# A recurrent trunk step on eight cores: the merge bias moves from TensorE to VectorE, the transposes to burst heads, three places are added to the row ring

**Profile.** One profiled execution on the slowest core, in us unless ns is written; L12 is line 12 of the kernel. 1 busy time (PEld: TensorE's weight loads), 2 busy tenths in 40 slices (PEclk: granted clock), 3 DMA queues, 4 the chain that ended last, 5 costly groups with the idle time before them and its releaser, 6 DMA issues.

```text
span 485.5 us, 5119 instructions; the slowest of 8 cores (476.3 to 485.5 us)
## 1 busy us (share of the span) xinstructions
PE 443.1 (91%) x1796; PEld 237.4 (49%) x1796; DVE 235.2 (48%) x365; ACT 188.5 (39%) x256; POOL 27.5 (6%) x60
## 2 busy tenths in 40 slices
PE   6789999999999999999999999999999996794750
PEld 2546373565565654646556464737374732231210
DVE  2643254443564643544646553638162758622225
ACT  3530247016263535361736263436154356110000
POOL 0010101010000000000010000010000000010002
PEclk9999999999999999999999999999999998797995
DMA  7999999669889869798998989898889999999932
GB/s 187 330 343 314 334 337 341 211 212 310 250 294 265 309 216 279 239 318 254 305 311 254 312 280 288 286 319 268 242 257 303 340 340 331 309 334 270 340 123 47
DMA packets 39923, 135.99 MB, mean 280 GB/s; under 512 B 4739, under 2 KB 7539, under 8 KB 39570
## 3 DMA queue, kind: packets, MB, share of 16 engines
q1 hardware_dynamic: 36610, 130.56, 84.0%
q10 hardware_dynamic: 2944, 3.35, 2.3%
q0 software_dynamic: 336, 1.67, 1.4%
HBM read 134.95 MB, written 0.62 MB: 279 GB/s over the span
## 4 chain that ended last, share of the span: by engine, by line
PE 76%; DMA 13%; DVE 4%; SPq 2%; ACT 2%; issue 1%; POOL 0%; DVEq 0%; ACTq 0%
PE ps L579 28%; PE ps L515 12%; PE ps L516 12%; PE ps L517 12%; DMA sb_all_raw<-row_w 10%; PE ps L574 6%; DMA sb_all_raw<-ub_w 3%; PE ps L535 2%; PE ps L528 1%; PE ps L527 1%; PE ps L529 1%; SPq L470 1%; DVE sb_long_z L1053 1%; DVE sb_long_z L1052 1%; PE ps L591 1%
## 5 line engine op out<-in xcount | busy, mean ns | idle before, releaser
L515 PE MATMUL ps<-sb_long_x_s,sb_long_hi 128*128 128x512 f32 x256 | 104.5, 408 | 8.0 <-DVE sb_long_x_s L806 6.0
L579 PE MATMUL ps<-sb_all_raw,sb_long_x_own 128*64 128x512 f32 x448 | 107.6, 597 | 0.0
L517 PE MATMUL ps<-sb_long_x_s,sb_long_lo 128*128 128x512 f32 x256 | 101.2, 395 | 0.0
L516 PE MATMUL ps<-sb_long_x_s,sb_long_hi 128*128 128x512 f32 x256 | 101.2, 395 | 0.0
L806 DVE TENSOR_TENSOR sb_long_lo<-sb_all_raw,sb_long_hi 128x1024 fp32r<-128x1024 f32 x32 | 39.1, 1223 | 76.6 <-ACT sb_long_hi L657 76.5
L515 PEld LDWEIGHTS ps<-sb_long_x_s,sb_long_hi 128*128 128x128 f32 x256 | 48.1, 188 | 32.6 <-issue 9.5
L579 PEld LDWEIGHTS ps<-sb_all_raw,sb_long_x_own 128*64 128x64 f32 x448 | 32.2, 136 | 64.6 <-issue 64.2
L719 ACT ACTIVATE sb_long_low<-ps 64x512 f32<-64x512 f32 x30 | 17.8, 594 | 114.9 <-PE ps L579 114.8
L958 DVE TENSOR_TENSOR sb_long_val<-ps,sb_long_low 64x512 f32<-64x512 f32 x26 | 17.7, 682 | 81.3 <-ACT sb_long_low L719 81.3
L657 ACT ACTIVATE sb_long_hi<-sb_all_raw 128x1024 fp32r<-128x1024 f32 x32 | 33.9, 1060 | 56.5 <-DMA sb_all_raw<-ub_w 56.1
L517 PEld LDWEIGHTS ps<-sb_long_x_s,sb_long_lo 128*128 128x128 f32 x256 | 48.1, 188 | 11.6
(11 more groups left out here) (107 smaller groups left out, 431.5 us busy)
## 6 DMA issues: line engine op xcount, KB each, us to landing
sb_all_raw<-row_w SPq DMA_DIRECT2D x184, 512.0 KB, 9.0
sb_all_raw<-ub_w SPq DMA_DIRECT2D x32, 512.0 KB, 10.3
sb_long_tail_raw<-row_w SPq DMA_DIRECT2D x24, 512.0 KB, 18.6
sb_all_raw<-long_x_hist SPq DMA_DIRECT2D x8, 432.0 KB, 10.8
sb_long_small_raw<-lru_w ACTq DMA_DIRECT2D x16, 128.0 KB, 6.8
sb_long_pool_w<-pool_w ACTq DMA_DIRECT2D x1, 1024.0 KB, 11.2
sb_long_x_own<-long_x_own SPq DMA_DIRECT2D x4, 160.0 KB, 9.5
sb_long_z<-long_x_rows POOLq DMA_DIRECT2D x1, 512.0 KB, 9.3
```

What stands on the lines that cost most here:

```text
L515: pe.matmul(out, hi, b.x_s[:, k, 0:r.u], start=k == 0, stop=False)
L516: pe.matmul(out, hi, b.x_s[:, k, r.u:], start=False, stop=False)
L517: ins = pe.matmul(out, lo, b.x_s[:, k, 0:r.u], start=False, stop=k == DT - 1)
L579: ins = pe.matmul(out, x, w, start=begin, stop=end)
```

**Starting point.**

- median of 3 runs: 489.86 us
- the profiled execution: 487.43 us
- its slowest core (core 2, `long`): span 485.5 us
- the other `long` cores: 479.6 to 485.3 us
- core 7 (`short`): 476.3 us
- TensorE, core 2: 443.1 us busy, 91% of the span
- VectorE, ScalarE, core 2: 235.2 and 188.5 us busy
- DMA, core 2: 135.99 MB, mean 280 GB/s

**Computes.**

```python
u_a, gate_a, u_b, gate_b, m_a, m_b = jnp.split(proj, cuts, axis=-1)
# u_a: pooled over windows 2, 4, 8, 16, minus u_a, times pool_w, times silu(gate_a)  -> y_a
# u_b: causal convolution of 4 taps, two 128-blocked gate matmuls, a linear recurrence
#      over all positions, times silu(gate_b)                                        -> y_b
g_a = jax.nn.sigmoid(m_a + b_merge[0])
g_b = jax.nn.sigmoid(m_b + b_merge[1])
merged = g_a * (y_a @ w_proj_a) + g_b * (y_b @ w_proj_b)
y = layernorm(2 ** 0.25 * x + merged @ w_out) * ln_g + ln_b
```

**Change tried.**

1. TensorE's bias matmul goes. SyncE's queue loads the panel's 512 values to all 128 partitions (256 KB) behind block 6 of each merge unit, into one of two places; from the third load on it first waits until VectorE has done the unit two before. In `long` VectorE makes `low` from the lower half plus the bias, which ScalarE did without it; in `short` the bank's copy becomes an addition.
2. In `long`, turns of the main part come only at the head of a burst, with a lag of 8 steps.
3. `dynamic_dma_scratch_size=4096`, and the row ring goes from 14 to 17 places in `long` and from 12 to 15 in `short`.
4. In `short` the four `x_own` parts are converted ahead of all splits.

```diff
-USE, LAG, LAST_LAG = 3, 10, 4
+USE, LAG, EDGE_LAG, LAST_LAG = 3, 10, 8, 4
...
                 if tick >= 0 and t % every == every - 1:
+                    if self.at_edges:
+                        self.turn_due()
                     for _ in range((tick + 1) * blocks // ticks - done):
                         self.row()
...
-LONG = Role("long", SEQ - OWN, HIST + 1, 0, True, False, (), 0, 14, 12, UB_TICKS)
-SHORT = Role("short", 0, 0, 8, False, True, ON_X, 7, 12, 3, UB_TICKS // 2)
+LONG = Role("long", SEQ - OWN, HIST + 1, 0, True, False, (), 0, 17, 12, UB_TICKS)
+SHORT = Role("short", 0, 0, 8, False, True, ON_X, 7, 15, 3, UB_TICKS // 2)
...
-            ("pick", [8, 8, r.tok], F32), ("bias", [8, PANEL], F32),
+            ("bias", [P, 2, PANEL], F32),
...
             sp.dma_start(raw, io["row_w"][row_offset(*which)]).then_inc(landed[plan.raw[j]], 16)
+            kind, p, h = which
+            if kind in ("m_a", "m_b") and h == BIAS_WITH:
+                m = p + (PANELS if kind == "m_b" else 0)
+                if m >= 2:
+                    sp.wait_ge(s.row_val, plan.merge_units[m - 2] + 1)
+                sp.dma_start(b.bias[:, m % 2, :], io["b_merge"][m].partition_broadcast(P)).then_inc(s.bias_landed, 16)
...
-    def merge_bias(u, kind, p):
-        if kind in ("m_a", "m_b"):
-            pe.wait_ge(s.bias_landed, 32)
-            pe.matmul(ps[0:tok, BANK_ROW[u % 2], :], b.pick[:, p + (PANELS if kind == "m_b" else 0), :], b.bias[:, :], start=False, stop=False)
...
     def sum_(u):
-        if not r.halves or plan.units[u][0] == "u_a":
+        if not r.halves or plan.units[u][0] in ("u_a", "m_a", "m_b"):
             return
...
+        if kind in ("m_a", "m_b"):
+            m = plan.merge_units.index(u)
+            dve.wait_ge(s.bias_landed, 16 * (m + 1))
+            dve.wait_ge(s.block_used, plan.done[j])
+            if r.halves:
+                dve.wait_ge(s.row_val, u)
+                dve.tensor_tensor(b.low[:, :], ps[OWN:P, BANK_ROW[u % 2], :], b.bias[OWN:P, m % 2, :], ALU.add).then_inc(s.row_low, 1)
+                dve.wait_ge(s.row_low, plan.lows[u])
+                dve.tensor_tensor(b.val[:, u % 2, :], src, b.low[:, :], ALU.add).then_inc(s.row_val, 1)
+            else:
+                dve.tensor_tensor(b.val[:, u % 2, :], src, b.bias[0:tok, m % 2, :], ALU.add).then_inc(s.row_val, 1)
+            return
...
-    own_steps = [plan.at["u_b", 0, part] for part in range(OWN_PARTS)]
+    for part in range(0 if r.older else OWN_PARTS):
+        x_own(part)
...
-    nc = bacc.Bacc("TRN2", target_bir_lowering=False, num_devices=1)
+    nc = bacc.Bacc("TRN2", target_bir_lowering=False, num_devices=1, dynamic_dma_scratch_size=4096)
```

More of the change, by code:

```diff
@@ L101, in __init__ @@
         self.steps, self.blocks, self.units, self.turns = [], [], [], []
-        self.mixing, self.mix_in = None, {}
+        self.mixing, self.mix_in, self.at_edges = None, {}, self.r.halves
         self.at, self.due, self.todo, self.tick_end = {}, [], [], []
@@ L123, in __init__ @@
                 self.tick_end.append(len(self.steps) - 1)
+        self.at_edges = False
         for unit in LAST:
@@ L146, in step, with turn_due @@
                 d[0] -= 1
-            while self.due and self.due[0][0] <= 0:
-                turn = self.due.pop(0)[1]
-                self.at["turn", *turn] = len(self.turns)
-                self.turns.append(turn)
-                self.steps.append(("turn", *turn))
+            if not self.at_edges:
+                self.turn_due()
+    def turn_due(self):
+        while self.due and self.due[0][0] <= 0:
+            turn = self.due.pop(0)[1]
+            self.at["turn", *turn] = len(self.turns)
+            self.turns.append(turn)
+            self.steps.append(("turn", *turn))
     def block(self, b):
@@ L180, in row @@
                     self.step(("mix", self.mixing[1]))
-                    self.due.append([LAG, ("mix", self.mixing[1])])
+                    self.due.append([EDGE_LAG if self.at_edges else LAG, ("mix", self.mixing[1])])
                     self.mixing = None
@@ L187, in row @@
                 if turn:
-                    self.due.append([LAST_LAG if turn == "out" else LAG, (turn, p)])
+                    self.due.append([LAST_LAG if turn == "out" else EDGE_LAG if self.at_edges else LAG, (turn, p)])
     def ranks(self):
@@ L271, in follow @@
                 self.behind[i + USE].append(("use", s[1]))
+        self.merge_units = [u for u, unit in enumerate(self.units) if unit[0] in ("m_a", "m_b")]
         upto = lambda kinds: [sum(k in kinds for k, _, _ in self.units[:u + 1]) for u in range(len(self.units))]
@@ L314, in inputs_of @@
     s = {"x_own": (P, DT, r.xo), "x_rows": (r.tok, D),
-         "keep": (P, r.starts), "mean": (r.xo, GROUPS, r.tok), "pick": (8, 8, r.tok)}
+         "keep": (P, r.starts), "mean": (r.xo, GROUPS, r.tok)}
     if r.older:
@@ L442 @@
 WARM_SLOT = UB_RAW + 11
+BIAS_WITH = 6
 def sync_program(sp, nc, r, b, plan, s, io, landed):
@@ L567, in row @@
                 pe.matmul(out, x_lo, hi, start=False, stop=False)
-                if first and a == 0:
-                    merge_bias(u, kind, p)
                 ins = pe.matmul(out, x_hi, lo, start=False, stop=last and a == 1)
@@ L639, in scalar_program @@
     act.dma_start(b.params[:, :], io["params"]).then_inc(s.params_landed, 16)
-    act.dma_start(b.pick[:, :, :], io[r.name + "_pick"]).then_inc(s.bias_landed, 16)
-    act.dma_start(b.bias[:, :], io["b_merge"]).then_inc(s.bias_landed, 16)
     act.dma_start(b.keep[:, :], io[r.name + "_keep"]).then_inc(s.keep_landed, 16)
@@ L755, in scalar_program @@
                 split(j)
-        if not r.older and i in own_steps:
-            x_own(own_steps.index(i))
         if i == plan.at["u_b", 0, 4]:
@@ L1227 @@
         "params": np.concatenate([channels(a[n]).transpose(0, 2, 1).reshape(P, -1) for n in ("conv_w", "conv_b", "lru_ba", "lru_bx", "lru_L", "pool_scale")], axis=1),
-        "b_merge": a["b_merge"].reshape(8, PANEL), "ln_g": a["ln_g"].reshape(1, D), "ln_b": a["ln_b"].reshape(1, D),
+        "b_merge": a["b_merge"].reshape(8, 1, PANEL), "ln_g": a["ln_g"].reshape(1, D), "ln_b": a["ln_b"].reshape(1, D),
         "ident": np.eye(P, dtype=f)}
@@ L1248 @@
         keep[begins // OWN] = 0
-        pick = np.zeros((8, 8, r.tok), f)
-        for p in range(8):
-            pick[p, p] = 1
         mean, mean_hist = np.zeros((r.xo, GROUPS, r.tok), f), np.zeros((r.samples * HIST, GROUPS, r.tok), f)
@@ L1262 @@
             mean[r.look + np.arange(r.tok), g, np.arange(r.tok)] -= 1
-        mine = {"x_own": x[:, :, r.older:], "x_rows": stream[r.hist:], "pick": pick, "mean": mean, "keep": np.broadcast_to(keep, (P, r.starts))}
+        mine = {"x_own": x[:, :, r.older:], "x_rows": stream[r.hist:], "mean": mean, "keep": np.broadcast_to(keep, (P, r.starts))}
         if r.older:
```

**Estimate beforehand.** TensorE bounds `long` cores from 100 to 360 us, DMA the tail; 13.2 us (bias) plus 1.4 (turns) take 14.6 off core 2, forecasting 475.2 us against 489.86. Own range 472 to 478; 8 in 10, 470.4 to 480.5.

**After the run.** The edit saved 2.8% of the run time.

The changed kernel takes **476.52 us** (median of four runs) against 490.11 us for the kernel before on the same chip: a ratio of 0.972, with a 95% interval of 0.969 to 0.975. In a later set of rounds, with five more runs, the ratio was 0.972 again (0.969 to 0.974). The forecast was 475.2 us and 14.6 us less; the medians differ by 13.6 us, and the means of the later rounds by 13.8.

A forecast was written before the change was run, and what follows sets the result against it.

The forecast's parts named there:

- The bias matmuls: TensorE bursts on `long` cores: removing the bias matmuls saves 13.2 us, their own time plus time lost on broken pairs.
- pairs-stay-broken rival: TensorE bursts: halves fall out of step for another reason, only 8.5 us busy time goes; 480.0 us, chance 0.11.
- VectorE at nothing: VectorE's bias additions, 5.5 us in all, lie off the path, so they cost 0.
- The bias loads at nothing: DMA engines: 2.1 MB more, 6.2 to 12.4 us, fits their idle time; cost 0, up to 3 us if transfers fall behind.
- SyncE's wait at nothing: SyncE's queue: its wait for the unit two before, 6 times, costs 0, since row blocks still land before use.
- The slower rival: SyncE's queue slips 16.5 us in each of 6 waits and TensorE loses 4 us each: 499 us, chance 0.03.
- The three places at nothing: Row ring: three more places gain 0, as the `u_b` ring holds the queue before the tail; other end 4.7 us.
- that rival: Deeper row ring pays: the queue reaches the tail three blocks ahead, 4.7 us more go; 470.5 us, chance 0.09.
- Core 7: The `short` core: 9 to 10 us saved from bias and early `x_own` conversion, span near 467; bounds 1.1 and 19.3.
- half of both: Core 7: about half of the bias's 8.4 us and of the 10.9 us wait for `x_own` is saved.
- The rival in which core 7 ends last: Core 7's VectorE chain eats its savings, so it sets the time: span 475.2, time 479.6 us, chance 0.12.
- The tail "as long as before": Stretch behind the last `u_b` stage on `long` cores: length unchanged; a change over 2 us would show the prediction wrong.

The follow-up runs named there:

- the paired version: Kernel before the change, with the bias matmul on `long` cores issued in both halves side by side, half the bias in each: 485.60 us, ratio 0.9921.
- two and half loads: Changed kernel with only the first two of eight bias loads and no queue wait, 474.48 us; or with all eight broadcast to 64 partitions, not 128, 474.40 us.
- the loads three times: Changed kernel with each bias load issued three times, twice to places nobody reads, and one row place less: 509.93 us, ratio 1.0418.
- the yardstick: The changed kernel measured once more, unedited, beside the follow-up kernels: 475.57 us, ratio 0.9715.
- the kernel with both improvements: Changed kernel with four `u_b` places instead of three, one row place less, and the bias broadcast to 64 partitions: 471.84 us, ratio 0.9638.

**Why the prediction was right, and where it was not.**

- **The bias matmuls.** -13.2 forecast, -13.4 measured in bursts. The pairs-stay-broken rival, which took the busy sum, is out. The working had the right parts, though not their sizes: the paired version puts 4.2 us on broken pairs and 9.3 on the matmuls' own time, where the prediction called a good part of a matmul's time lost beside 8 x 1.00.
- **The turns.** -1.4 forecast, -1.5 in the stretch.
- **VectorE at nothing** held but for the bank behind `proj_a`: 0.8 us of wait, and 1.0 us of stretch, on core 2 in the profiled execution. The reason given, that a bank is needed again only a whole unit (7 us) later, doesn't hold for a unit of 4 blocks. But what made `val` late is the `u_b` block ahead of it in VectorE's order, so this is chiefly a price of the transfers and not of the additions.
- **The bias loads at nothing**: mis-sized by about 1 us (two and half loads gain 0.8 to 1.3), and the sign given for it, a wait for transfers before 350 us, came on core 2 in this form. The 12 us of DMA time are the upper of the two ends the text gave (6.2 and 12.4), so 28.6 - 14.6 - 12.4 left the lower slack, 1.6 us, where I counted on it as enough. It was nearly enough; with the loads three times TensorE waits throughout the stretch.
- **SyncE's wait at nothing**: held, within 0.7 us. The slower rival, which had it grow into a wait of TensorE, needed a slip of 12.5 us; the longest in the changed kernel is 9.2 us on core 0 (8.9 on core 2), once. It passed 12.5 us in the kernel with the loads three times, and TensorE lost time there, but with the packets' own time as a second cause.
- **The three places at nothing**: probably mis-sized, as 1.0 us (mean span) to 1.4 (mean time) go with them. The argument that more rows only add backlog missed that a queue held at the `u_b` ring issues 17 blocks instead of 14 afterwards; that this is how they pay was not tested. The rule of the Trainium skill behind that rival (Perfetto Trace Analysis, Optimization Strategy: the same gap repeating can mean too few buffers) agrees with the trace in kind, but the buffers that were short were those of `u_b`: 2.8 us for one place, 1 us for three of rows.
- **Core 7**: -9 to -10 forecast, with a span near 467. The profiled execution has 466.1, but the means of the rounds with the yardstick tell another story: 473.6 us before, 468.5 after, -5.1. The execution shown of before had a high value of a core that varies between 468 and 478. The step that failed is "half of both": of `x_own`'s 10.9 us nothing stayed, and waits for the low part of the convolution took part of the bias's 8.4, as they grew from 10.3 us to 16.8 even with `x_own` as before. The rival in which core 7 ends last didn't come in the changed kernel, though 474.7 us in one run, 0.6 below the slowest core, shows how near it is.
- **The tail "as long as before"**: in the two traces it grew from 78.0 to 80.3 us on the mean of the long cores, over the 2 us that the prediction gave as a sign of being wrong. Most of this is the execution of before that was shown: its mean span of cores 0 to 5 was 482.5 us, where the means of the later runs lie at 485.3 to 485.6. Against these the parts close: 13.4 + 1.5 + 1 - 1 = 14.9 against 14.1 measured. The rest, 0.8 us, is little over the standard error of two such means. That the forecast came within about 1 us has some luck in it: the +1 of the places and the -1 of the loads, both forecast as nothing, cancelled.

**What to carry to other kernels.**

Read an operation's price from the lengths of two stretches that differ by it alone, never from its busy time: a matmul on one half of the array, put between matmuls that run in pairs, cost 2.0 us of its burst here, and 1.7 in the mean of the eight, where its two records in the groups add up to 1.06 us (8.5 us for eight). When TensorE's time is cut and the DMA share is 0.89, ask what the new share will be: here it came to 0.97, where taking 8 us of DMA time away gave back about 1 us, and adding 34 us, in a kernel whose queue waited longer too, cost 34. Where a wait names VectorE, ask what VectorE's own order had been waiting for; here it was a transfer. Where a queue is held by one ring in a fixed order, give the place to that ring.

**What the runs showed of the hardware.**

**Broadcast packets are slow, and unevenly so.** Single loads of 128 packets took between 0.67 and 3.2 us of the 16 engines on the `long` cores in the second run of the change, by the same packet records. With 64 partitions the mean packet of the seven cores fell from 192 to 135 ns, and to 150 ns in the kernel with both improvements; with three loads together it rose to 240. All eight cores read the same rows at nearly the same time; that this is the cause was not tested.

**The granted clock of core 7 follows its waits.** With the early conversion its TensorE works from 26 us on, and its granted clock from 25 to 50 us is 0.91; behind the 12.0 us of waiting, it is 0.87 from 50 to 100. With `x_own` back, and so the wait first, the two are 0.72 and 0.97:

```profile
25.00:50.00 25.00, 18.90 (x92) 15.29 (x91) 18.58 (x35) 12.20 (x16) 2.42 (x4) 0.91 1.00 333
50.00:100.00 50.00, 41.87 (x225) 36.02 (x226) 37.61 (x55) 33.17 (x46) 10.34 (x25) 0.87 1.00 339
```
```profile
25.00:50.00 25.00, 12.62 (x55) 10.39 (x55) 17.83 (x35) 14.62 (x20) 2.09 (x4) 0.72 1.02 335
50.00:100.00 50.00, 48.42 (x267) 41.44 (x266) 41.32 (x63) 33.45 (x47) 11.02 (x27) 0.97 1.00 339
```

So the stretch with the lower mean clock moved with the wait, and core 7 gained no more than 1 us by the move.

**A VectorE operation beside one of GpSimd** took 0.95 us instead of its median of 0.43: L893 on core 2 of the profiled execution, while L1075 ran, shown with the result. On core 1 L893 took 0.42 us, ahead of L1075, and the next operation but one, at 243.02 beside L1075 (242.99, 0.73 us), took 1.25 instead of 0.69. The Trainium skill (SBUF — State Buffer, SBUF: two separate sides) has the two engines take turns, an instruction at a time, on a pair of ports that they share; the trace agrees in kind, as both of these operations outlast the one of GpSimd that they stand beside.
